# Mixture of experts: one packed table word per block for the expert and its flags, in place of five separate reads

**Trace summary.** How to read it: one execution, slowest core, us unless ns; L and a number is a source line. 1 busy time by engine, 2 the same in 40 slices (tenths; PEclk the granted TensorE clock), 3 DMA queues, 4 the chain that set the end, 5 groups by cost and what they waited for, 6 DMA issues and landing times. The chain is left out here.

```text
span 2103.5 us, 29595 instructions
## 1 busy us (share of the span) xinstructions
PE 1768.0 (84%) x7610; PEld 1212.9 (58%) x7611; DVE 1103.1 (52%) x1432; ACT 716.2 (34%) x804; POOL 322.7 (15%) x405
## 2 busy tenths in 40 slices
PE   6985998889999799998178998899999999988810
PEld 3444545745444645554156886678888877767610
DVE  5933884245655001111836647766446576577638
ACT  3331322311111111111135536554435465466502
POOL 2100110000000000000312222223222222212115
PEclk9997999999999899998579999999999999999955
DMA  8127303530111511012248768977546677789787
GB/s 241 30 80 156 100 24 121 194 146 30 60 61 38 183 40 60 31 60 77 83 157 306 266 231 296 322 252 255 212 179 239 239 271 258 267 314 321 272 319 321
DMA packets 152373, 373.97 MB, mean 178 GB/s; under 512 B 20864, under 2 KB 29136, under 8 KB 151280
## 3 DMA queue, kind: packets, MB, share of 16 engines
q1 hardware_dynamic: 136000, 314.38, 43.4%
q0 software_dynamic: 13872, 49.97, 6.4%
q10 hardware_dynamic: 2448, 8.91, 1.0%
HBM read 308.99 MB, written 64.23 MB: 177 GB/s over the span
## 5 line engine op out<-in xcount | busy, mean ns | idle before, releaser
L1469 DVE TENSOR_TENSOR split<-raw,split 128x2048 f32 (+1 forms) x188 | 430.3, 2290 | 155.1 <-ACT split L1376 138.2
L1104 PE MATMUL UP<-arena 128*128 128x512 f32 x1024 | 447.6, 595 | 8.2 <-issue 7.0
L1376 ACT ACTIVATE split<-raw 128x2048 f32 (+1 forms) x188 | 359.8, 1915 | 195.3 <-DMA raw<-in_moe_w 94.8
L1577 PE MATMUL H<-split,xH 128*128 x736 | 304.9, 414 | 62.3 <-DVE split L1469 60.6
L1104 PEld LDWEIGHTS UP<-arena 128*128 128x128 f32 x1024 | 193.0, 191 | 239.8 <-issue 238.4
L1579 PE MATMUL H<-split,xL 128*128 x736 | 295.1, 401 | 0.0
L1578 PE MATMUL H<-split,xH 128*128 x736 | 293.9, 399 | 0.0
L955 PE MATMUL UP<-arena 128*128 128x512 f32 x512 | 224.1, 596 | 0.0
L1577 PEld LDWEIGHTS H<-split,xH 128*128 128x128 f32 x736 | 142.1, 193 | 99.9 <-issue 73.1
L805 DVE SCALAR_TENSOR_TENSOR arena<-arena,UP 128x512 f32<-128x512 f32 x32 | 22.0, 688 | 323.8 <-ACT arena L527 322.1
L955 PEld LDWEIGHTS UP<-arena 128*128 128x128 f32 x512 | 96.9, 192 | 116.4 <-issue 116.4
(11 more groups left out here) (248 smaller groups left out, 1949.5 us busy)
## 6 DMA issues: line engine op xcount, KB each, us to landing
raw<-in_moe_w SPq DMA_DIRECT2D x384, 512.0 KB, 4.7
arena<-in_x SPq DMA_DIRECT2D x32, 512.0 KB, 4.3
arena<-y_d SPq DMA_DIRECT2D x32, 512.0 KB, 18.7
arena<-W_d SPq DMA_DIRECT2D x16, 512.0 KB, 3.3
arena<-in_ssm_w_out SPq DMA_DIRECT2D x2, 4096.0 KB, 13.4
arena<-T_d SPq DMA_DIRECT2D x16, 512.0 KB, 3.7
arena<-G_d SPq DMA_DIRECT2D x32, 256.0 KB, 4.1
h_d<-arena SPq DMA_DIRECT2D x16, 512.0 KB, 2.9
```

Source lines behind the costliest of these rows:

```text
L1104: last = nc.tensor.matmul(UP[nh][:, BK * vg:BK * vg + BK], hT[i % 2][:, P * k:P * k + P], w[:, D * vg + BK * nh:D * vg + BK * nh + BK], st ...
L1376: nc.scalar.activation(out, raw[j % RAW][:, :], ACT.Copy).then_inc(s_pH, 1)
L1469: sub = lambda out, a, h: nc.vector.tensor_tensor(out=out, in0=a, in1=h.bitcast(F32), op=ALU.subtract)
L1577: nc.tensor.matmul(out, aH, wH[:, at], start=start, stop=False)
```

**Timings so far.**

- median of 3 executions: 2108.22 us (2108.18 to 2115.53)
- the profiled execution: 2105.44 us, span 2103.5 us, mean granted TensorE clock 0.932
- TensorE (PE) busy: 1768.0 us, 84%
- VectorE (DVE) busy: 1103.1 us, 52%
- ScalarE (ACT) busy: 716.2 us, 34%
- weight pieces split: L1376 ACT x188, 1915 ns each; L1469 DVE x188, 2290 ns each
- weight loads: 384 of 512 KB, 4.7 us from issue to landing

**Task.**

```python
def hier_moe(h, w_group, w_expert, w1, w3, w2):
    ...
    padded = ((counts + ROW_BLOCK - 1) // ROW_BLOCK) * ROW_BLOCK
    pad_end = jnp.cumsum(padded)
    ...
    blk_start = jnp.arange(n_blk) * ROW_BLOCK
    blk_e = jnp.minimum(jnp.sum(pad_end[None, :] <= blk_start[:, None], axis=1), N_EXPERTS - 1)
    xr = xt[row_token].reshape(n_blk, ROW_BLOCK, d)

    def expert_block(args):
        xb, e = args
        return (jax.nn.silu(xb @ w1[e]) * (xb @ w3[e])) @ w2[e]

    yr = lax.map(expert_block, (xr, blk_e)).reshape(cap, d)
    out = jnp.zeros((n, d), f32).at[row_token].add(yr.astype(f32) * row_gate[:, None])
```

**Patch.** The table holds one word a block in place of four. Its upper part (the word divided by 16) is the expert of the block before; bit 3 says that this block ends an expert of several blocks, bit 2 that the end just before it frees weights, and the two lowest bits that an expert of one block (2) or of several (1) ended just before it. A step reads the one word and takes it apart by division and remainder in registers, where each branch and each use of the expert's number needs it. VectorE's part of the step is changed as ScalarE's, shown here; rows of the routing that prepare constants are left out.

```diff
@@ -914,20 +915,20 @@
                    op=ALU.is_equal).then_inc(s_oh, 1)
 
             be = rt_be
-            link(ts(rt_bk, be, pf, None, ALU.is_le))
-            link(red(rt_eb[:, 0:1], rt_bk, AX.X, ALU.add))
-            link(ts(rt_eb[:, 0:1], rt_eb[:, 0:1], float(NE - 1), None, ALU.min))
-            link(ts(rt_bk, be, rt_b1, None, ALU.is_equal))
-            link(red(rt_eb[:, 1:2], rt_bk[:, 0:NE - 1], AX.X, ALU.add))
-            link(red(rt_eb[:, 2:3], rt_bk[:, 0:NE - 2], AX.X, ALU.add))
             link(ts(rt_mu, rt_nb, 1.5, None, ALU.is_ge))
-            link(tt(out=rt_bk, in0=rt_bk, in1=rt_mu, op=ALU.mult))
-            link(red(rt_eb[:, 3:4], rt_bk[:, 0:NE - 1], AX.X, ALU.add))
+            link(tt(out=rt_wc, in0=rt_wc, in1=rt_mu, op=ALU.subtract))
+            link(stt(out=rt_bk, in0=be, scalar=pf, in1=rt_wc, op0=ALU.is_equal, op1=ALU.mult))
+            link(ts(rt_mu, rt_mu, 8.0, None, ALU.mult))
+            link(stt(out=rt_w1, in0=be, scalar=rt_b1, in1=rt_mu, op0=ALU.is_equal, op1=ALU.mult))
+            link(tt(out=rt_bk, in0=rt_bk, in1=rt_w1, op=ALU.add))
+            link(ts(rt_w1, be, pf, 16.0, ALU.is_lt, ALU.mult))
+            link(tt(out=rt_bk, in0=rt_bk, in1=rt_w1, op=ALU.add))
+            link(red(rt_eb, rt_bk[:, 0:NE - 1], AX.X, ALU.add))
             dve.sem_inc(s_rt, 1)
-            link(nc.vector.tensor_scalar(blk[:, WORDS * NBT:WORDS * NBT + 1], be[0:1, NE - 1:NE], 1.0, None, ALU.subtract))
+            link(nc.vector.tensor_scalar(blk[:, NBT:NBT + 1], be[0:1, NE - 1:NE], 1.0, None, ALU.subtract))
             dve.wait_ge(s_tb, 2)
-            link(nc.vector.tensor_copy(blk[:, 0:WORDS * NBT].rearrange("o (v b) -> o v b", v=WORDS),
-                                       AX2[0][0:1, 0:WORDS * P].rearrange("o (v b) -> o v b", v=WORDS)[:, :, 0:NBT]))
+            link(nc.vector.tensor_copy(blk[:, 0:NBT],
+                                       AX2[0][0:1, 0:NBT]))
...
@@ -1166,9 +1167,7 @@
             last.then_inc(s_tb, 1)
 
             pe.wait_ge(s_rt, 5)
-            for v in range(WORDS):
-                last = nc.tensor.matmul(AX2[0][0:1, P * v:P * v + P], rt_eb[:, v:v + 1], ident[:, :], start=True, stop=True)
-            last.then_inc(s_tb, 1)
+            nc.tensor.matmul(AX2[0][0:1, 0:P], rt_eb, ident[:, :], start=True, stop=True).then_inc(s_tb, 1)
...
         word = lambda eng, j, hi: eng.value_load(blk[0:1, bass.ds(j, 1)], min_val=0, max_val=hi)
-        last_block = lambda eng: eng.value_load(blk[0:1, WORDS * NBT:WORDS * NBT + 1], min_val=0, max_val=NB - 1)
+        ended = lambda w: w // 16
+        expert = lambda w: w // 16 + (w % 4 + 1) // 2
+        behind_several = lambda w: w % 2 > 0
+        behind_single = lambda w: w % 4 > 1
+        frees = lambda w: w % 8 > 3
+        ends_several = lambda w: w % 16 > 7
+        last_block = lambda eng: eng.value_load(blk[0:1, NBT:NBT + 1], min_val=0, max_val=NB - 1)
...
             def step(g, j, peeled):
-                e = word(act, g, NE - 1)
-                multi = word(act, 3 * NBT + g, 1)
+                w = word(act, g, 16 * NE - 1)
+                e = expert(w)
                 if not peeled:
-                    new = word(act, NBT + g - 1, 1)
-                    single = new - word(act, 3 * NBT + g - 1, 1)
-                    freed = word(act, 2 * NBT + g - 1, 1)
-                    with act.If(single > 0):
+                    with act.If(behind_single(w)):
                         high(e, 2)
                         act.nop()
                 rows_high(g + 1, 1 - j, 0, not peeled)
                 if not peeled:
-                    with act.If(single > 0):
+                    with act.If(behind_single(w)):
                         high(e, 3)
                         act.nop()
-                    with act.If(multi > 0):
+                    with act.If(ends_several(w)):
                         high(e + 1, 2)
                         act.nop()
                     hidden_high(g - 1)
-                    with act.If(single > 0):
+                    with act.If(behind_single(w)):
                         high(e, 4)
                         act.nop()
-                    with act.If(multi > 0):
+                    with act.If(ends_several(w)):
                         high(e + 1, 3)
                         act.nop()
                 rows_high(g + 1, 1 - j, 1, not peeled)
                 if not peeled:
-                    with act.If(new > 0):
+                    with act.If(w % 4 > 0):
                         high(e, 5)
                         act.nop()
-                    with act.If(multi > 0):
+                    with act.If(ends_several(w)):
                         high(e + 1, 4)
                         act.nop()
-                    before = word(act, g - 1, NE - 1)
-                    with act.If(freed > 0):
+                    with act.If(frees(w)):
                         act.wait_ge(s_2a, g)
-                        high(before + 2, 0)
+                        high(e + 1, 0)
                         act.nop()
                     copy_y(g - 1, 1 - j)
-                    with act.If(freed > 0):
-                        high(before + 2, 1)
+                    with act.If(frees(w)):
+                        high(e + 1, 1)
                         act.nop()
                 silu(g, j)
 
@@ -1503,45 +1504,41 @@
                 low(1, j)
...
@@ -1620,9 +1617,10 @@
                     last.then_inc(s_2a if jp == 4 else s_2, 1)
 
             def step(g, j, peeled):
-                e = word(pe, g, NE - 1)
+                w = word(pe, g, 16 * NE - 1)
+                e = expert(w)
                 if not peeled:
-                    before = word(pe, g - 1, NE - 1)
+                    before = ended(w)
...
-        blk = sb("blk", [1, WORDS * NBT + 1], I32)
+        blk = sb("blk", [1, NBT + 1], I32)
```

More of the change, by code:

```diff
@@ L30 @@
 NB = SLOTS // P
-WORDS = 4
 NBT = NB + 4
@@ L154, in build_mixer @@
         rt_bk = rv(NE)
-        rt_eb = rv(4)
-        rt_mu = rv(NE)
+        rt_eb = rv(1)
+        rt_mu, rt_w1, rt_wc = rv(NE), rv(NE), rv(NE)
         rt_b1 = rv(1)
@@ L841, in _ @@
             link(nc.vector.tensor_copy(pf, pi))
+            link(nc.vector.memset(rt_wc[:, 0:NE - 2], 6.0))
+            link(nc.vector.memset(rt_wc[:, NE - 2:NE], 2.0))
             link(ts(rt_b1, pf, 1.0, None, ALU.add))
@@ L1505, in step @@
             def step(g, j, peeled):
-                e = word(dve, g, NE - 1)
-                multi = word(dve, 3 * NBT + g, 1)
+                w = word(dve, g, 16 * NE - 1)
+                e = expert(w)
                 if not peeled:
[L1509 to L1512, removed]
+                    with dve.If(behind_single(w)):
                         low(e, 2)
@@ L1516, in step @@
                 if not peeled:
-                    with dve.If(single > 0):
+                    with dve.If(behind_single(w)):
                         low(e, 3)
                         dve.nop()
-                    with dve.If(multi > 0):
+                    with dve.If(ends_several(w)):
                         low(e + 1, 2)
@@ L1531, in step @@
                 if not peeled:
-                    with dve.If(new > 0):
+                    with dve.If(w % 4 > 0):
                         low(e, 5)
                         dve.nop()
-                    with dve.If(multi > 0):
+                    with dve.If(ends_several(w)):
                         low(e + 1, 4)
                         dve.nop()
-                    before = word(dve, g - 1, NE - 1)
-                    with dve.If(freed > 0):
-                        low(before + 2, 0)
+                    with dve.If(frees(w)):
+                        low(e + 1, 0)
                         dve.nop()
                     copy_y(g - 1, 1 - j)
-                    with dve.If(freed > 0):
-                        low(before + 2, 1)
+                    with dve.If(frees(w)):
+                        low(e + 1, 1)
                         dve.nop()
```

**Outcome.** The kernel now needs 1.6% less time.

| | before | after |
|---|---|---|
| median of 4 executions | 2109.78 us (2108.18 to 2115.53) | 2077.81 us (2075.02 to 2083.79) |
| ratio | | 0.9837, 95% interval 0.9819 to 0.9855 |
| the profiled execution, its span | 2105.44, 2103.5 us | 2075.02, 2073.1 us |
| expert stage, first to last product with weights | 929.6 us | 903.8 us |

The kernel became 1.6% faster by the ratio, and the medians differ by 32 us, where some 12 us had been forecast.

The account below looks back on a forecast made before the run. It took TensorE to bound several-block stretches, and pieces and the weight stream single-block ones. A saving of 18 x 0.7 = 12.6 us there, under 1 us from the table and nothing elsewhere led to 2096 us, between 2080 and 2110.

Parts of the forecast that it names:

- Which stretch is limited by what: Expert stage: TensorE 98% busy where experts have several blocks; about 86% at successive single-block experts, where DMA at 0.89 takes over.
- Size at a single-block boundary: Start of a block's step between single-block experts: 0.7 us saved at each of about 18 boundaries, 12.6 us in all.
- the 2.07 us: VectorE, from hm to its next split: register work said to make up 2.07 us of its idle 3.16 us.
- the suspicion that the weight stream would swallow a part: Expert stage: a DMA stream already the limit could swallow the saving, time near 2106 us; within 0.5% given 0.36.
- At the other boundaries TensorE is full and the saving is worth nothing: Expert stage, boundaries other than the about 18 single-block ones: TensorE is full, so the saving is worth nothing.
- the shorter routing: Building the shorter table, one product and a copy of one row for four: under 1 us, since it waits for the row product.
- Arithmetic at every use, the rival for a slower kernel (2131 us): Expert number worked out again at every use: adds 0.5 us to each of 46 blocks, 23 us, 2131 us; slower given 0.12.
- TensorE's own register work changes nothing: TensorE in the expert stage: its own register work is hidden behind queued products, so no change from it.

**Why the prediction was wrong.**

The main cause of the measured gain: at the start of each block's step ScalarE and VectorE read five table words one after the other (a sixth later on), and both engines stood still while they did, 0.7 to 1.0 us a read. With the packed word in place and those reads put back, unused, on both engines and TensorE, the kernel took 2116.75 us against 2077.81 us without them and 2109.78 us before the change. The gain in the expert stage is the reads, and none of it is the arithmetic or the branches; the smaller table gave 1.5 us in the routing. Two terms of the forecast failed: it put the boundaries where TensorE looked full at nothing, and they gave 6.5 us; and it put 12.6 us on the boundaries of single-block experts, which gave 17.1 us.

- **Which stretch is limited by what: right for one kind, wrong for the other.** The prediction said that in runs of single-block experts TensorE waits for pieces and the weight stream, and that late splits also hold the next load back. The steps of this kind gave 17.1 us (392.5 to 375.4 us over the 17 steps of 19.5 us or more), TensorE's waits for pieces fell from 60.6 to 43.2 us. Where an expert has several blocks it took TensorE's 98% for full, which the third point answers.
- **Size at a single-block boundary: too small, and not by the count.** The prediction took 18 boundaries at 0.7 us, a third of the 2.07 us by which VectorE was late in one row, 12.6 us in all. Measured: 1.0 us in each of 17 long steps. The count held: in 18 places of the stage VectorE's next operation after hm (the gated hidden values, its last operation of a step) is a split. The third was a guess, and the 2.07 us counted only from the end of ScalarE's piece, which had itself been begun 1.91 us late behind ScalarE's own reads. The rows had a better bound: from the start of hm to the next split VectorE took 3.85 us with five reads, of which 0.7 us is its own operation. After the change a like boundary took 0.59 us. So each of the four reads saved took (3.85 - 0.59) / 4 = 0.8 us at this boundary; the runs with two and with four reads put back gave 0.7 to 1.0 us a read. Not all of it reached the end: ScalarE's waits for loads rose from 94.8 to 144.4 us, so the suspicion that the weight stream would swallow a part was right.
- **"At the other boundaries TensorE is full and the saving is worth nothing": this step failed outright.** The 28 nearly full steps gave 6.5 us. Busy for 98% is not full: where they follow one another, every second such step was 0.6 to 1.2 us longer than the 17.76 us of the others, and a wait for hL, the low part of the hidden values, stood in it, which a busy share of 98% does not point out. In the kernel before, from 1498 us on:

```profile
1498.15 0.60 ACT L1382 ACTIVATE xH<-XB 128x512 fp32r<-128x512 f32 x1 [3.56 <-issue]
...
1499.48 0.69 DVE L1469 TENSOR_TENSOR xL<-XB,xH 128x512 fp32r<-128x512 f32 x1 [2.46 <-ACT xH L1382]
...
1500.97 2.29 DVE L1469 TENSOR_TENSOR split<-raw,split 128x2048 f32 x1 [0.80 <-ACT split L1376]
...
1503.18 0.68 DVE L1469 TENSOR_TENSOR hL<-HB,hH 128x512 fp32r<-128x512 f32 x1
...
1504.18 0.49 PE L1577 MATMUL YB<-split,hH 128*128 x1 [0.65 <-DVE hL L1469]
```

  ScalarE began the step's first operation, xH, the high part of the next block's rows, late by its reads (3.56 us idle with no releaser), VectorE waited 2.46 us for it, the split that belongs ahead of hL ran into hL's time, and TensorE waited 0.65 us. After the change these steps take 17.96 to 18.02 us. With the reads back on ScalarE they take 18.7 to 19.2 us, with those on VectorE 18.0 to 18.4 us: here it is ScalarE's reads that count most.
- **The ends of the stage, left out of the sum.** What lies ahead of the first whole step and behind the last gave 2.1 us, the shorter routing 1.5 us where under 1 us was forecast. The table's copy waited 8.84 us for TensorE's product in place of 10.24 us, and TensorE makes one product there in place of four.
- **Arithmetic at every use, the rival for a slower kernel (2131 us): wrong.** The forecast feared 0.5 us more in each of 46 blocks, for which it had no row. With all reads back the kernel was 0.3% slower than the one before, some 6 us or 0.14 us a block; whether that is the arithmetic was not tried.
- **TensorE's own register work changes nothing: right,** though none of the rows that the forecast cited shows it. With its one read put back alone the kernel took 2081.92 us, and its full steps kept 17.74 and 17.93 to 18.02 us.
- **Some 3 us of the profile's 30.4 us are no effect at all:** the mixer ahead of the change ran 3.7 us shorter (its end scatters by over 6 us between six profiles), and what follows the stage 0.4 us longer. So stage and routing, 27.3 us, are what the change is worth by the profile. Of these the forecast had 12.6 us and under 1 us for the table; it missed 6.5 us at the nearly full steps, 4.5 us at the long ones and 2.1 us at the ends.

Why a saving on one engine alone would have looked small: with the reads back on ScalarE only the kernel took 2108.38 us, on VectorE only 2107.36 us, so either engine's reads were enough to lose the gain, and taking the other's away (and TensorE's) from 2116.75 us was worth only 8 to 9 us. And why their place is a cause beside their number: with four reads more on both engines in the middle of the step the kernel took 2082.33 us. Two more on both at its start took 2089.24 us; the 7 us between these two are within what the scatter of four executions each leaves open, but the stage was 905.1 us with the one and 917.4 us with the other.

The Trainium skill's page "Perfetto Trace Analysis" (Per-instruction lifecycle, on instructions of DVE and Act) says that the sequencer hands an instruction to a queue and is then free for the next one, and that the profile shows only the engine's part. The trace agrees: one read and its branches vanish behind the 0.68 us of hm, while with five VectorE stood idle for 3.16 us, under the name "issue".

**What to carry to other kernels.**

In a loop steered by a table, count the register reads in a row between one engine's last operation of a step and its first of the next, at 0.7 to 1.0 us each (measured here on VectorE and ScalarE). They cost when what runs before them is short (here 0.6 us) and others wait for the engine, and next to nothing where the engine would wait anyway: pack the words into one, or move the reads to the middle of the step (tried here with reads whose results nobody uses), and do it on every engine of the chain at once, since one alone gave 8 to 9 us of the 39. And a stretch at 98% is worth a look at the lengths of its steps: if they alternate, the longer ones still have a wait in them.

**What the runs showed of the hardware.**

- A read of one word from the on-chip table into a register, with its bookkeeping, held VectorE's instruction stream for 0.7 to 1.0 us (from hm to the next split 0.60 us with none added, 2.46 us with two, 3.88 us with four; from hm to xL 4.7 us with four), at least as long as a whole operation on 128x512 elements (0.68 us). On ScalarE it was 1.0 us (from sil to xH 0.47 us with none added, 4.65 us with four). Arithmetic on registers was not measured by itself: with the packed form and all reads back, the kernel was 6 us slower than the one before, 0.14 us a block.
- The stalls of two engines in a row at the same place do not add up: 30.6 us for ScalarE's reads, 29.6 us for VectorE's, and 38.9 us for both together with TensorE's one read.
- Idle time called "issue" says nothing of its price: on ScalarE, 9.1 us of it went with a stage of 903.8 us, 55.8 us (reads in the middle of the step) with one of 905.1 us, and 116.0 us (the kernel before) with one of 929.6 us.
